# A hybrid retention and attention block in f32: the down projection by seven block products, type by type through a ring of operands

## The chip, the cores and the metric

The kernel runs on one core of one Trainium2 chip. The time is device microseconds of one execution; below stand the median of three executions of the kernel before, and one more that the hardware profiler recorded. PE is the tensor engine (PEld its weight loads), DVE the vector engine, ACT the scalar engine, POOL GpSimd, SP the engine that issues DMAs.

## The reference

All is float32, 1024 tokens by 1024 features, hidden width 2816.

```python
for i in range(DEPTH):
    h = rmsnorm(x, mix_norm_g[i])
    ...
    x = x + jnp.concatenate([ret, att], axis=-1) @ w_o[i]
    h = rmsnorm(x, ffn_norm_g[i])
    x = x + (jax.nn.silu(h @ w_ffn_gate[i]) * (h @ w_ffn_up[i])) @ w_ffn_down[i]
    gate = jax.nn.sigmoid(rmsnorm(x, ple_norm_g[i]) @ w_ple_gate[i])
    x = x + gate * (p[i] @ w_ple_proj[i])
return rmsnorm(x, final_norm_g)
```

The change is in the line with `w_ffn_down` and in what hands it its operands.

## The kernel before

Each engine's program is written out by hand, in six parts (`pe_1` to `pe_6` and so on); counted semaphores tie them together. Every float32 operand of a product is split in two fp32r parts: ACT casts the raw values (the high part), DVE or POOL subtracts it from them (the low part), and a product is three matmuls, high x high, high x low and low x high, each 128x128 weights against 512 columns.

*Gate and up* (`pe_5`, 22 blocks of 128 hidden rows; the first, block 0, in `pe_4` without the scheme). A block multiplies its gate and up weights with the normalised activations by a scheme of seven block products (`ORDER`: A11, S1, S2, A12, S3, S4, A22), each 4 k x 3 = 12 matmuls (L1504 to L1506). The sums S1 to S4 of the weights are made by POOL (`sums`, L1433 to L1441), the parts by ACT (`weight_hi`, L1452) and DVE (`weight_lo`, L1462). Between products ACT copies (L1552, L1567) and DVE adds (L1606 before S3, L1615 before A22). The output is silu(gate) x up: silu at L1576 and L1585 (ACT), the product at L1621 (h1, tokens 512 to 1023) and L1600 (h0, tokens 0 to 511) on DVE. SP stores h1 and h0 to the DRAM scratch `HID` (L1479, L1481) and loads the weights of block j+2 (`sp_gate_up`).

*Down.* The plain product, in 11 groups of two hidden blocks. A group takes from `HID` two rows of 128 x 1024 and two of `w_ffn_down` (`sp_down`, L1496), each split by ACT (`down_hi`, L1654) and DVE (`down_lo`, L1658). PE (`pe_down`, L1672 to L1674) makes 16 outputs, 8 token tiles by 2 halves, of 2 x 3 matmuls, in banks 4 to 7 in turn; DVE adds each to X (`add_down`, through `add_x`, L1250). PE waits before each group until all four low parts are there; the parts of groups 1 to 9 lie in turn in HTH and HTL, those of groups 0 and 10 in WF. DVE makes the parts of the next group between the adds. Ten pieces of the next stage's weights (`sp_piece`, `piece_hi`, `piece_lo`, the first two split on POOL at L1767) come in beside it through two buffers in TMP.

## Time and profile before

| | us |
|---|---|
| median of 3 runs | 1326.9 (1324.6 to 1327.26) |
| profiled execution | 1324.82 |
| its span, first to last instruction | 1323.0 |
| PE busy | 1275.8 |
| DVE, ACT, POOL busy | 669.9, 458.3, 261.0 |
| moved by DMA | 95.07 MB, mean 72 GB/s |
| mean granted TensorE clock | 0.993 |

In the page a line of the costliest groups reads: source line, engine, operation, output <- inputs with their shapes, how often; then busy time and mean of one; then how long the engine stood idle before them and who ended that. Matmuls overlap: the duration of one is longer than the distance from its start to the next one's. The down projection runs from 957 to 1199 us, gate and up from about 545 to 953.5.

### The profile page before, as it was taken

The page shows a single profiled execution, that of the slowest core. Times are in us where ns is not written, and L with a number is a line of the kernel's source. Part 1 is how long each engine was busy: PE and PEld are TensorE (multiplying, and loading weights), DVE is VectorE, ACT ScalarE, POOL GpSimd, SP SyncE. Part 2 cuts the span into 40 slices and gives each one's busy share as a digit, 9 for nine tenths or more (in the row PEclk, how much of TensorE's full clock was granted, in tenths as well). Part 3 has the DMA queues.
Part 4 walks back from the last instruction along what each step waited for, and adds up shares of the span by engine and source line. Part 5 has one row for each costly group of instructions (what it writes and reads, how often), then busy time and mean ns, then how long its engine had stood idle before and what let it go on. Part 6 is the DMA issues. An engine that isn't in the chain of part 4 may idle for free.

```text
span 1323.0 us, 17385 instructions
## 1 busy us (share of the span) xinstructions
PE 1275.8 (96%) x6172; PEld 1074.2 (81%) x6172; DVE 669.9 (51%) x1228; ACT 458.3 (35%) x866; POOL 261.0 (20%) x407
## 2 busy tenths in 40 slices
PE   6999999978998999999999999999899999999997
PEld 6888778877888888878888888888788888888886
DVE  4544444466655326763334333433366777664434
ACT  5732222245656214433333333333221222214322
POOL 2233433331000002352223222322000000000001
PEclk9999999989999999999999999999999999999999
DMA  6411101010011400222332233132143432320002
GB/s 212 124 48 33 49 32 32 0 40 1 0 64 65 143 1 1 64 83 77 96 96 64 80 96 94 58 88 97 66 178 113 135 114 96 105 103 0 1 33 95
DMA packets 88164, 95.07 MB, mean 72 GB/s; under 512 B 4128, under 2 KB 68512, under 8 KB 88096
## 3 DMA queue, kind: packets, MB, share of 16 engines
q1 hardware_dynamic: 87808, 93.65, 22.3%
q8 instruction: 42, 0.69, 0.2%
q10 hardware_dynamic: 288, 0.52, 0.1%
q14 instruction: 26, 0.21, 0.1%
HBM read 78.43 MB, written 15.73 MB: 71 GB/s over the span
## 4 chain that ended last, share of the span: by engine, by line
PE 79%; issue 11%; POOL 5%; DVE 2%; ACT 1%; DMA 1%; POOLq 0%; SPq 0%; ACTq 0%; DVEq 0%
PE PS L1504 10%; PE PS L1505 10%; PE PS L1506 10%; PE PS L1672 6%; PE PS L1673 6%; PE PS L1674 6%; PE PS L882 3%; PE PS L206 3%; PE PS L208 3%; PE PS L207 3%; PE PS L898 3%; PE PS L1982 2%; PE PS L1981 2%; PE PS L1980 2%; PE PS L1991 2%
## 5 line engine op out<-in xcount | busy, mean ns | idle before, releaser
L1250 DVE TENSOR_TENSOR X<-X,PS 128x512 f32<-128x512 f32 x192 | 131.5, 686 | 125.0 <-PE PS L1674 71.8
L206 PE MATMUL PS<-WF,HTH 128*128 128x512 f32 (+1 forms) x448 | 177.0, 395 | 2.5 <-ACT X L340 1.8
L208 PE MATMUL PS<-WF,HTL 128*128 128x512 f32 (+1 forms) x448 | 173.6, 387 | 0.0
L207 PE MATMUL PS<-WF,HTH 128*128 128x512 f32 (+1 forms) x448 | 173.3, 387 | 0.0
L1506 PE MATMUL PS<-HTH,WF 128*128 128x512 f32 x336 | 130.8, 389 | 0.0
L1505 PE MATMUL PS<-HTL,WF 128*128 128x512 f32 x336 | 130.8, 389 | 0.0
L1504 PE MATMUL PS<-HTH,WF 128*128 128x512 f32 x336 | 130.8, 389 | 0.0
L1504 PE MATMUL PS<-WF 128*128 128x512 f32 x252 | 98.2, 390 | 3.1 <-issue 3.1
L206 PEld LDWEIGHTS PS<-WF,HTH 128*128 128x128 f32 x448 | 84.6, 189 | 17.6 <-issue 2.2
L1505 PE MATMUL PS<-WF 128*128 128x512 f32 x252 | 98.1, 389 | 0.0
L1506 PE MATMUL PS<-WF 128*128 128x512 f32 x252 | 98.1, 389 | 0.0
L208 PEld LDWEIGHTS PS<-WF,HTL 128*128 128x128 f32 x448 | 84.3, 188 | 16.2
L207 PEld LDWEIGHTS PS<-WF,HTH 128*128 128x128 f32 x448 | 84.5, 189 | 14.8
L1462 DVE TENSOR_TENSOR WF<-RAW,WF 128x512 fp32r<-128x512 f32 x63 | 47.0, 747 | 96.6 <-ACT WF L1452 96.6
L1506 PEld LDWEIGHTS PS<-HTH,WF 128*128 128x128 f32 x336 | 63.1, 188 | 13.1
L1504 PEld LDWEIGHTS PS<-HTH,WF 128*128 128x128 f32 x336 | 63.1, 188 | 13.0
L1505 PEld LDWEIGHTS PS<-HTL,WF 128*128 128x128 f32 x336 | 63.1, 188 | 13.0
L219 POOL TENSOR_SCALAR ST<-ST 128x1 f32<-128x1 f32 x24 | 5.3, 223 | 335.0 <-ACT TMP L213 222.4
L523 ACT ACTIVATE TMP<-PS,ST 128x384 f32<-128x384 f32 x32 | 18.6, 580 | 142.1 <-PE PS L208 142.1
L597 DVE TENSOR_TENSOR TMP<-TMP,TAB 128x256 f32<-128x256 f32 x64 | 24.4, 423 | 82.2 <-ACT TMP L524 82.2
L1674 PE MATMUL PS<-HTH 128*128 128x512 f32 x160 | 62.3, 389 | 0.0
L1673 PE MATMUL PS<-HTH 128*128 128x512 f32 x160 | 62.3, 389 | 0.0
(234 smaller groups left out, 2659.8 us busy)
## 6 DMA issues: line engine op xcount, KB each, us to landing
RAW<-in_w_ffn_gate SPq DMA_DIRECT2D x22, 512.0 KB, 4.3
RAW<-in_w_ffn_up SPq DMA_DIRECT2D x22, 512.0 KB, 5.5
hid<-TMP SPq DMA_DIRECT2D x44, 256.0 KB, 2.2
RAW<-hid SPq DMA_DIRECT2D x22, 512.0 KB, 3.3
RAW<-in_w_ffn_down SPq DMA_DIRECT2D x22, 512.0 KB, 3.5
X<-in_x SPq DMA_DIRECT2D x16, 512.0 KB, 4.6
RAW<-in_w_in SPq DMA_DIRECT2D x32, 256.0 KB, 3.2
RAW<-in_w_o SPq DMA_DIRECT2D x16, 256.0 KB, 3.4
```

Source lines behind the costliest of these rows:

```text
L206: nc.tensor.matmul(dst, HTH[:, k, tok], w_h, start=(k == 0), stop=False)
L207: nc.tensor.matmul(dst, HTH[:, k, tok], w_l, start=False, stop=False)
L208: last = nc.tensor.matmul(dst, HTL[:, k, tok], w_h, start=False, stop=(k == K - 1))
L882: last = nc.tensor.matmul(dst, a[:, tok], b[:, blk], start=(i == 0), stop=(i == 4))
L1250: nc.vector.tensor_tensor(x, x, src, ALU.add).then_inc(done, 1)
L1462: nc.vector.tensor_tensor(part(name, 1), part_raw(j, name), part(name, 0).bitcast(F32), ALU.subtract).then_inc(f_w_lo, 1)
L1504: nc.tensor.matmul(dst, w_h, m_h, start=(first and k == 0), stop=False, skip_group_check=True)
L1505: nc.tensor.matmul(dst, w_h, m_l, start=False, stop=False, skip_group_check=True)
L1506: last = nc.tensor.matmul(dst, w_l, m_h, start=False, stop=(k == 3), skip_group_check=True)
L1672: nc.tensor.matmul(dst, h_h, w_h, start=(jj == 0), stop=False)
L1673: nc.tensor.matmul(dst, h_h, w_l, start=False, stop=False)
L1674: last = nc.tensor.matmul(dst, h_l, w_h, start=False, stop=(jj == GROUP - 1))
```

## The change

Down is computed by the same kind of scheme as gate and up. The hidden blocks 0 to 19 are taken in five chunks of four: two even blocks and two odd ones as the two halves of the sum's index, tokens 0 to 511 and 512 to 1023 as the halves of the rows, and the two halves of the output's columns. A chunk is seven products, each a step of 4 token tiles x 2 k x 3 = 24 matmuls (`pe_step`), in two sets of four banks; three of the products begin a sum, the other four are added to what stands in the banks, and after each step DVE adds the four banks to one quarter of X (`add_step`, 35 x 4 adds). The last pair of blocks, 20 and 21, is the old group 10 (16 outputs, `pe_down`).

The operands of the row side are seven per pair: e0, o0, o1, e1 and three sums, and one difference takes the place of e1. `row_sums` on POOL makes them when a pair of gate/up blocks is done (four subtractions or additions 128x512), and SP stores them in `HID`, which is now seven types by pair; the last pair has four stores. Buffers for the hidden rows alternate between even and odd blocks (`hidden`), and the waits of silu and of the products for finished stores change with that. Block 0 is stored with its pair.

The operands of the weight side are B11, B21, B22 and four sums T1 to T4 of 128 x (2 x 512), which POOL makes for each chunk from the four quarters of `w_ffn_down` (`moving_sum`). Both operands of a step go through a ring of six places: ACT casts both (`ring_hi`), DVE makes the low part of the weight side (`ring_lo`, three steps ahead, between the second and the third add), POOL that of the row side (`rows_lo`). Step 0 needs one such pair, and `ring_lo` of steps 0 to 2 stands in the last gate/up block. The low parts of the last group are made after the adds of steps 31 to 34. Pieces 0 to 5 of the next stage's weights go through one buffer, GB, in place of two.

Aside from this, three counters of the norms become one, and a semaphore of a table is joined with another's.

```diff
--- before.py
+++ after.py
...
-        HID = nc.dram_tensor("hid", (FF, S), F32, kind="Internal").ap()
+        PAIRS = NB // 2
+        HID = nc.dram_tensor("hid", (7, PAIRS, P, HALF), F32, kind="Internal").ap()
...
+        SUM5 = tmp(1536, HALF)
+        HS1, HS2, HS4 = tmp(0, HALF), tmp(HALF, HALF), tmp(1024, HALF)
+        E01 = tmp(2048, 1024)
+
+        def hidden(j):
+
+            a = 2048 + 1024 * (j % 2)
+            return tmp(a, HALF), tmp(a + HALF, HALF)
 
...
+                elif j == NB - 2:
+                    sp_moving(e, 0, (0, 1))
                 else:
-                    sp_down(e, 0, (0, 1) if j == NB - 2 else (2, 3))
+                    sp_moving(e, 0, (2, 3))
+                    sp_rows(e, 0)
+                    sp_rows(e, 1)
+                    sp_rows(e, 2)
+                sp_store(e, j)
+            for u in range(5, STEPS):
+                sp_rows(e, u)
+                c, q = u // 7, u % 7
+                if q == 6:
+                    sp_moving(e, c + 1, (0,))
+                if c and q == 2:
+                    sp_moving(e, c, (1, 3))
+                if c and q == 3:
+                    sp_moving(e, c, (2,))
+                if u >= 12 and u % 4 == 0:
+                    sp_piece(e, u // 4 - 3)
+            sp_moving(e, CHUNKS, (1, 3, 2))
+
+        def sp_store(e, j):
+            h0, h1 = hidden(j)
+            i = j // 2
+
+            def store(op, src, done):
+                e.dma_start(HID[op, i], src).then_inc(done, 16)
+            if i == PAIRS - 1:
                 e.wait_ge(f_h1, j + 1)
-                e.dma_start(HID[j * P:(j + 1) * P, HALF:S], H1).then_inc(s_h1, 16)
+                store(2 if j % 2 else 3, h1, s_rows)
+                if j % 2:
+                    sp_rows(e, 3)
                 e.wait_ge(f_h0, j + 1)
-                e.dma_start(HID[j * P:(j + 1) * P, 0:HALF], H0).then_inc(s_h0, 16)
-            for g in range(1, NG):
-                for n in range(4):
-                    e.wait_ge(d_lo, 4 * (g - 1) + n + 1)
-                    sp_down(e, g, (n,))
-                if g <= 6:
-                    sp_piece(e, g - 1)
...
-            e.wait_ge(f_h0, j)
-            nc.scalar.activation(SILU0, a, ACT.Silu).then_inc(f_silu0, 1)
+            if pairs:
+                e.wait_ge(s_rows, 48 * pairs)
+                e.wait_ge(f_hs, 4 * pairs if j % 2 else 4 * pairs - 1)
+            nc.scalar.activation(h0, a, ACT.Silu).then_inc(f_silu0, 1)
             if more:
                 weight_hi(e, j + 1, "A12")
                 weight_hi(e, j + 1, "S3")
             else:
-                for n in range(4):
-                    down_hi(e, 0, n)
+                ring_hi(e, 1)
             e.wait_ge(f_prod, upto(j, "S4"))
...
-                e.wait_ge(s_h0, 16 * j)
-                nc.vector.tensor_tensor(H0, SILU0, bank(bank_x(j)), ALU.mult).then_inc(f_h0, 1)
+                h0, _ = hidden(j)
+                nc.vector.tensor_tensor(h0, h0, bank(bank_x(j)), ALU.mult).then_inc(f_h0, 1)
...
+            _, h1 = hidden(j)
+            nc.vector.tensor_tensor(h1, h1, SUM5, ALU.mult).then_inc(f_h1, 1)
             if more:
                 weight_lo(e, j + 1, "S4")
             else:
-                for n in range(4):
...
+        def row_sums(e, i):
+            (e0, e1), (o0, o1) = hidden(2 * i), hidden(2 * i + 1)
+            if i == 0:
+                e.wait_ge(f_t14_lo, 4)
+            else:
+                e.wait_ge(s_row_sums, 64 * i)
+            e.wait_ge(f_h1, 2 * i + 2)
+            nc.gpsimd.tensor_tensor(HS1, e1, o1, ALU.add).then_inc(f_hs, 1)
+            e.wait_ge(f_h0, 2 * i + 1)
+            e.wait_ge(f_hs, 4 * i + 1)
+            nc.gpsimd.tensor_tensor(e1, e0, e1, ALU.subtract).then_inc(f_hs, 1)
+            nc.gpsimd.tensor_tensor(HS2, HS1, e0, ALU.subtract).then_inc(f_hs, 1)
+            e.wait_ge(f_h0, 2 * i + 2)
+            e.wait_ge(f_hs, 4 * i + 3)
+            nc.gpsimd.tensor_tensor(HS4, o0, HS2, ALU.subtract).then_inc(f_hs, 1)
...
                 e.wait_ge(s_g[j % 2], 32 * (j // 2 + 1))
                 sums(e, j, (1, 2, 3, 4))
-
-        HTH_F = HTH[:, :, :].rearrange("p k s -> p (k s)")
...
+        DOWN = (("B11", 0, 0), ("B21", 1, 1), ("T1", 3, 1), ("T2", 4, 0), ("B22", 6, 1), ("T3", 5, 0), ("T4", 2, 0))
+        TARGET = ((0, 0), (0, 0), (1, 1), (0, 1), (0, 1), (1, 1), (1, 0))
+        DOWN_BANK = ((2, 3, 4, 5), (6, 7, 0, 1))
...
+        PLACE = ((0, 0), (0, 1), 8192, (1, 0), 12288, (1, 1))
+        FREED = ("A11", "S1", "S2", "A12", "S3", "S4")
...
+        PLACE_OF = [LATE.get(u, u % 6) for u in range(STEPS)]
...
+        def sp_rows(e, u):
...
+            if u >= 5:
+                e.wait_ge(r_alo, u - 3)
+            c, op = u // 7, DOWN[u % 7][1]
+            done, _ = rows_arrived(u)
+            e.dma_start(as_2(rows_raw(u)), HID[op, 2 * c:2 * c + 2].rearrange("a p n -> p a n")).then_inc(done, 16)
...
+        def sp_moving(e, c, which):
+            w = t_in["w_ffn_down"]
+            for g in which:
+                if c and g == 0:
+                    e.wait_ge(r_t, 4 * c - 3)
+                    e.wait_ge(d_lo, 7 * c - 6)
+                if c and g == 1:
+                    e.wait_ge(r_t, 4 * c)
+                if c and g == 2:
+                    e.wait_ge(d_lo, 7 * c - 1)
+                if c and g == 3:
+                    e.wait_ge(r_t, 4 * c - 1)
+                    e.wait_ge(d_lo, 7 * c - 2)
...
+        def moving_sum(e, c, n):
+            if n == 0:
+                if c == 0:
+                    e.wait_ge(s_row_sums, 64 * (PAIRS - 1))
...
+                    e.wait_ge(d_lo, 7 * c)
...
+                nc.gpsimd.tensor_tensor(T_BUF, raw(2), raw(0), ALU.subtract).then_inc(r_t, 1)
+            if n == 1:
+                moving_arrived(e, c, 3)
+                e.wait_ge(d_lo, 7 * c + 3)
+                nc.gpsimd.tensor_tensor(T_BUF, raw(3), T_BUF, ALU.subtract).then_inc(r_t, 1)
+            if n == 2:
+                e.wait_ge(r_t, 4 * c + 1)
+                nc.gpsimd.tensor_tensor(raw(2), raw(3), raw(2), ALU.subtract).then_inc(r_t, 1)
+            if n == 3:
+                moving_arrived(e, c, 1)
+                e.wait_ge(d_lo, 7 * c + 4)
+                e.wait_ge(r_t, 4 * c + 2)
+                nc.gpsimd.tensor_tensor(T_BUF, raw(1), T_BUF, ALU.subtract).then_inc(r_t, 1)
...
+        def ring_hi(e, u):
+            c, q = u // 7, u % 7
+            before = used_by(u)
+            if before is None:
+                e.wait_ge(f_prod, upto(NB - 1, FREED[u]))
             else:
-                e.wait_ge(f_down, 16 * (g - 1))
-            nc.scalar.copy(down_part(g, n, 0), raw(n)).then_inc(d_hi, 1)
-
...
+            if name[0] == "T":
+                e.wait_ge(r_t, 4 * c + int(name[1]))
+            else:
+                moving_arrived(e, c, {"B11": 0, "B21": 1, "B22": 3}[name])
+            nc.scalar.copy(ring(u, 1, 0), as_2(moving_raw(u))).then_inc(d_hi, 1)
...
+        def ring_lo(e, u):
+            e.wait_ge(d_hi, 2 * u + 1)
+            nc.vector.tensor_tensor(ring(u, 1, 1), as_2(moving_raw(u)), ring(u, 1, 0).bitcast(F32),
                                     ALU.subtract).then_inc(d_lo, 1)
...
+        def rows_lo(e, u):
+            e.wait_ge(d_hi, 2 * u + 2)
+            nc.gpsimd.tensor_tensor(ring(u, 0, 1), as_2(rows_raw(u)), ring(u, 0, 0).bitcast(F32),
+                                    ALU.subtract).then_inc(r_alo, 1)
...
+        def pe_step(e, s):
+            q = s % 7
+            e.wait_ge(d_lo, s + 1)
+            e.wait_ge(r_alo, s + 1)
+            before = same_banks(s)
+            for p in range(4):
...
+                    e.wait_ge(f_h0, NB)
+                dst = bank(DOWN_BANK[DOWN[q][2]][p])
+                for k in range(2):
+                    h_h, h_l = (ring(s, 0, y)[:, k, p * P:p * P + P] for y in range(2))
+                    w_h, w_l = (ring(s, 1, y)[:, k, :] for y in range(2))
+                    nc.tensor.matmul(dst, h_h, w_h, start=(q < 3 and k == 0), stop=False, skip_group_check=True)
+                    nc.tensor.matmul(dst, h_h, w_l, start=False, stop=False, skip_group_check=True)
+                    last = nc.tensor.matmul(dst, h_l, w_h, start=False, stop=(k == 1), skip_group_check=True)
+                last.then_inc(f_down, 1)
...
+        def add_step(e, s, p):
+            q = s % 7
+            late, half = TARGET[q]
...
+                e.wait_ge(f_added, 4 * (s - 1) + p + 1)
+            elif s == 1:
+                e.wait_ge(f_added, p + 1)
...
+        def down_lo(e, n):
...
+        def pe_down(e, more):
+            e.wait_ge(d_lo, STEPS + 4)
             for t in range(T):
...
         def dve_5(e):
...
-            for g in range(NG - 1):
-                for n in range(16):
-                    add_down(e, g, n)
-                    if n % 4 == 1:
-                        down_lo(e, g + 1, n // 4)
-                if 3 <= g <= 6:
-                    piece_lo(e, g - 1)
+            for s in range(STEPS):
+                add_step(e, s, 0)
+                add_step(e, s, 1)
+                if s + 3 < STEPS:
+                    ring_lo(e, s + 3)
+                add_step(e, s, 2)
+                add_step(e, s, 3)
+                if s >= 18 and s % 4 == 2 and s <= 30:
+                    piece_lo(e, (s - 10) // 4)
+                if s >= 31:
+                    down_lo(e, s - 31)
 
...
```

## Rows read from the trace of the kernel before

**Rows 1.** The page: busy time of each engine, share of the span.

```profile
PE 1275.8 (96%) x6172; PEld 1074.2 (81%) x6172; DVE 669.9 (51%) x1228; ACT 458.3 (35%) x866; POOL 261.0 (20%) x407
```

**Rows 2.** One source line: count, ns min/median/max, first and last start.

```profile
L1672 PE MATMUL PS<-HTH x160: 388/389/390, 980.5 to 1175.6; 128*128 128x512 f32 x160
```

**Rows 3.** Timeline at block 21's end: start, us, engine, line.

```profile
952.24 4.62 DVE L1658 TENSOR_TENSOR WF<-RAW,WF 128x1024 fp32r<-128x1024 f32 x4
...
953.30 0.39 PE L1506 MATMUL PS<-WF 128*128 128x512 f32 x1
...
957.01 0.47 PE L1672 MATMUL PS<-WF 128*128 128x512 f32 x1 [3.33 <-DVE WF L1658]
...
959.68 0.63 PE L1673 MATMUL PS<-WF 128*128 128x512 f32 x1
...
960.11 0.63 PE L1674 MATMUL PS<-WF 128*128 128x512 f32 x1
...
961.41 0.39 PE L1672 MATMUL PS<-WF 128*128 128x512 f32 x1
```

**Rows 4.** Stretches: busy time by engine, PEclk (granted clock), DMA share, GB/s.

```profile
957.00:962.00 5.00, 4.99 (x15) 4.03 (x16) 1.54 (x3) 0.48 (x1) 0.00 (x0) 0.66 0.77 242
...
567.00:570.00 3.00, 0.10 (x1) 0.13 (x2) 3.00 (x4) 1.73 (x3) 2.83 (x2) 1.00 0.00 0
...
570.00:574.00 4.00, 4.00 (x18) 3.32 (x19) 4.00 (x3) 0.63 (x1) 3.56 (x3) 1.00 0.14 52
```

**Rows 5.** Timeline at the end of group 9, PE and DVE.

```profile
1171.98 0.39 PE L1674 MATMUL PS<-HTH 128*128 128x512 f32 x1
...
1172.41 0.69 DVE L1250 TENSOR_TENSOR X<-X,PS 128x512 f32<-128x512 f32 x1 [0.67 <-PE PS L1674]
...
1173.77 0.69 DVE L1250 TENSOR_TENSOR X<-X,PS 128x512 f32<-128x512 f32 x1 [0.67 <-PE PS L1674]
...
1174.38 1.22 DVE L1658 TENSOR_TENSOR WF<-RAW,WF 128x1024 fp32r<-128x1024 f32 x1
...
1175.51 0.68 DVE L1250 TENSOR_TENSOR X<-X,PS 128x512 f32<-128x512 f32 x1
```

**Rows 6.** Source lines: ns min/median/max, first and last start.

```profile
L1658 DVE TENSOR_TENSOR HTH<-RAW,HTH x20: 1218/1220/1225, 962.6 to 1152.6; 128x1024 fp32r<-128x1024 f32 x20
...
L1654 ACT CAST HTH<-RAW x20: 1037/1048/1057, 961.5 to 1135.9; 128x1024 fp32r<-128x1024 f32 x20
...
L1767 POOL TENSOR_TENSOR WF<-TMP,WF x2: 2397/2398/2400, 985.7 to 1007.4; 128x1024 fp32r<-128x1024 f32 x2
...
L1438 POOL TENSOR_TENSOR TAB<-RAW x21: 1287/1288/1742, 545.9 to 911.7; 128x512 f32<-128x512 f32 x21
```

**Rows 7.** Timeline in block 1, PE, POOL and DVE.

```profile
566.46 0.39 PE L1506 MATMUL PS<-HTH,WF 128*128 128x512 f32 x1
...
566.94 1.72 POOL L1441 TENSOR_TENSOR TAB<-RAW,GB 128x512 f32<-128x512 f32 x1
...
567.46 1.75 DVE L1462 TENSOR_TENSOR WF<-RAW,WF 128x512 fp32r<-128x512 f32 x1
...
569.13 0.67 DVE L1615 TENSOR_TENSOR TMP<-TMP,PS 128x512 f32<-128x512 f32 x1
...
569.90 0.47 PE L1504 MATMUL PS<-WF 128*128 128x512 f32 x1 [3.06 <-issue]
```

**Rows 8.** Timeline of a steady stretch, DVE, PE and ACT.

```profile
799.32 0.69 DVE L1621 TENSOR_TENSOR TMP<-TMP 128x512 f32<-128x512 f32 x1 [1.95 <-ACT TMP L1585]
...
801.21 0.39 PE L1504 MATMUL PS<-HTH,WF 128*128 128x512 f32 x1
...
807.33 0.63 ACT L1452 CAST WF<-GB 128x512 fp32r<-128x512 f32 x1
...
809.63 0.70 DVE L1606 TENSOR_TENSOR PS<-TMP,PS 128x512 f32<-128x512 f32 x1 [0.96 <-PE PS L1506]
```

**Rows 9.** DMA issues: count, KB each, median us to landing.

```profile
RAW<-hid SPq DMA_DIRECT2D x22, 512.0 KB, 3.3
```

More of the change, by code:

```diff
@@ L1465, in sp_5 @@
         def sp_5(e):
-            for q in range(2):
-                e.wait_ge(f_h1 if q else f_h0, 1)
-                e.dma_start(quarter(HID[0:P, :], q), two(Z_H[q])).then_inc(s_h1 if q else s_h0, 16)
             e.wait_ge(f_t14_lo, 8)
@@ L1606, in dve_block @@
             nc.vector.tensor_tensor(y, SUM5, x, ALU.add).then_inc(f_u4, 1)
+            if not more:
+                ring_lo(e, 0)
             if j == 1:
@@ L1624, in dve_block @@
             else:
-                for n in range(4):
-                    down_lo(e, 0, n)
+                ring_lo(e, 2)
             hidden_0(j)
@@ L1656, in down_lo @@
-        def down_lo(e, g, n):
-            e.wait_ge(d_hi, 4 * g + n + 1)
-            nc.vector.tensor_tensor(down_part(g, n, 1), raw(n), down_part(g, n, 0).bitcast(F32),
-                                    ALU.subtract).then_inc(d_lo, 1)
-        def pe_down(e, g, more=None):
-            e.wait_ge(d_lo, 4 * g + 4)
+                if j % 2 == 0:
+                    row_sums(e, j // 2 - 1)
+            moving_sum(e, 0, 0)
+            for u in range(STEPS):
+                c, q = u // 7, u % 7
+                if c and q == 1:
+                    moving_sum(e, c, 0)
+                if q in (3, 4, 5):
+                    moving_sum(e, c, q - 2)
+                rows_lo(e, u)
+                if u in (14, 18):
+                    piece_lo(e, (u - 14) // 4)
@@ new lines, in build, with used_by, ring @@
+        LATE = {30: 0, 31: 1, 32: 3, 33: 5, 34: 0}
+        PLACE_OF = [LATE.get(u, u % 6) for u in range(STEPS)]
+        def used_by(u):
+            return max((v for v in range(u) if PLACE_OF[v] == PLACE_OF[u]), default=None)
+        def ring(u, which, y):
+            place = PLACE[PLACE_OF[u]]
+            if type(place) is tuple:
+                r, late = place
+                k = 4 * r + 2 * which
+                return (HTL if y else HTH)[:, k:k + 2, late * HALF:late * HALF + HALF]
+            a = place + 2048 * which + 1024 * y
+            return WF[:, a:a + 1024].rearrange("p (k n) -> p k n", k=2)
@@ L1784, in sp_piece @@
             if z < 6:
[L1785 removed]
+                e.wait_ge(e_lo, z)
             else:
[L1787 removed]
+                e.wait_ge(d_lo, STEPS + 4)
             half, c = (z - 2) // 4, (z - 2) % 4
```

238 lines of the change are left out of this document (151 added, 87 removed).

## The prediction, made before the changed kernel had run

> **What bounds the kernel now.** I read the page's busy times first: PE is busy 96% of the span, DVE 51%, ACT 35%, POOL 20% [rows 1]. The tensor engine sets the time almost everywhere, so a change that removes matmuls pays where the others keep up. The next view is the one line of the down projection's matmuls. A matmul lasts 389 ns there, but they overlap, so the duration is not the price. The price is the distance of two starts: the first of group 1 starts at 980.5 and the last row of the same line in group 9 at 1175.6 [rows 2]. Nine groups hold 9 x 96 = 864 matmuls, and the last L1672 is the 862nd, so 195.1 / 861 = 0.2266 us each. A group of 96 takes 21.75 us, a gate/up block of 7 x 12 = 84 takes 19.03 us. Between 980.5 and 1175.6 PE never waits.
>
> Third, the seam between gate/up and down. The last gate/up matmul starts at 953.30, the next would start at 953.53, and the first of down starts at 957.01, released by DVE L1658 [rows 3]: DVE makes all four low parts of group 0 (4.62 us from 952.24) before PE may start anything. That is a gap of 3.48 us. Behind it matmuls start 0.43 us apart until about 960.9 [rows 3], with a granted clock of 0.66 over those 5 us [rows 4], which is a stretch at 1.2 in place of 2.4 GHz. Group 1 starts at 980.5 where 953.53 + 21.75 = 975.28 was due. The seam costs 5.2 us in all: 3.5 of gap and 1.7 of slow clock.
>
> **The change part by part.** A step is one block product: 4 token tiles x 2 k x 3 = 24 matmuls, 24 x 0.2266 = 5.44 us. Five chunks of four hidden blocks take 35 steps, 840 matmuls, where groups 0 to 9 had 960. Group 10 stays as it was, 96.
> *Matmuls removed:* 120 x 0.2266 = 27.2 us, all on the path, since these were back to back. Matmul shapes stay 128x128 by 512, so does the pace.
>
> *The old seam goes:* step 0 needs one low part from DVE and one from POOL, and both are made inside block 21. Let B be the start of block 21. SP stores block 20, then issues the two moving loads and rows 0 to 2 at about B+3.5; a 512 KB load lands in 3.3 us [rows 9]; five of them queued take perhaps until B+10. ACT's two casts (2 x 1.05) and POOL's subtract (2.40) [rows 6] end near B+14.5; PE needs them at B+19. Its banks 2 and 3 are free, 4 and 5 wait for block 20. So 5.2 us are saved, both gap and slow clock. What is late next is step 2. T2 is formed by POOL after the low rows of step 2 (B+24.4), cast by B+25.6, and DVE waits for it within step 0 with two adds behind the wait. DVE then splits it (1.22) and adds, and reaches the first add of step 1 by B+28.8; PE needs that at B+29.9. Cost 0, at most about 1.5 us if DVE is held up once more.
>
> *A new seam:* DVE runs down_lo(3) after the last add of step 34, and PE starts group 10 only behind it. From the old rows: an add starts 0.43 us after the start of the output's last matmul (1171.98 to 1172.41), a split 0.61 us after the add before it (1173.77 to 1174.38) [rows 5], it lasts 1.22 [rows 6], and PE starts 0.15 after DVE's end (956.86 to 957.01) [rows 3]. Sum 2.41, less the 0.23 to the next start: 2.2 us lost. Whether the clock falls behind it: the gap before 569.90 was 3.2 us beyond the pace and the stretch after it ran at 1.00 [rows 4, 7]; the one before 957.01 was 3.48 and it fell [rows 4]. Ours is shorter than both, so I take 0; the bound is the 1.7 us of the other.
>
> *DVE in a step:* four adds, 0.61 to 0.69 us each, and one split of 1.13 to 1.22 [rows 5, 6], about 3.7 of 5.44 us; before it was 3.7 for four outputs too. The pieces of the gate weights add two 512-wide operations in four of the 35 steps. PE's only close wait on DVE is between two neighbouring steps in the same banks (add of tile p against the same tile a step later), which leaves DVE about 3.2 us to be late. The last piece (piece_lo(5), at step 30) waits for ACT's cast of step 34 and of the piece, about 3.6 us into step 31; add_step of step 31 is behind it, and PE asks for that only at step 33. Hidden.
> *ACT:* two casts, 2.1 us a step [rows 6].
>
> *POOL:* per chunk seven low rows and four operand sums, 11 operations 1024 wide at 2.40 us [rows 6] = 26.4 us of 38.1. The ring runs up to four steps ahead of PE. I followed one chunk: with moving_sum 1 as the first (it waits for the low part made in the middle of step 7c-1), the low rows of step 7c+3 are ready about 7 us after step 7c starts against 16.3 needed, those of step 7c+8 after 27 against 43.5. No wait on PE. Two pieces in chunk 2 make it 13 operations, 31.2 us, still inside.
>
> *The shared port.* In rows where both read two operands in SBUF at once, each is longer: DVE's 512-wide split took 1.75 us while POOL's sum took 1.72 [rows 7], against 688 to 693 ns and 1288 ns (medians) [rows 6, 8]; an add that reads PSUM took 0.67 at such a time [rows 7]. So only ring_lo is touched, by about 1.1 us, and POOL's operation by up to 0.45. At 1.35 times, a POOL operation of 2.40 becomes 3.24 and a chunk 35.6 us, still under 38.1; DVE's step becomes 4.8 us, under 5.44. Cost 0.
> The Trainium skill (SBUF — State Buffer, Who interferes with whom) says that the pair is held for a whole instruction and that the loser blocks fully; the measured 1.1 us of a 1.29 us operation agrees nearly. Applied to a 2.40 us operation, this is the second rival.
>
> *SP and DMA:* seven 256 KB stores a pair in place of four, and 512 KB of rows a step. Loads are 512 KB x (1 + 4/7) in 5.44 us, about 150 GB/s, where 957 to 962 moved 242 [rows 4]. In SP's order the row loads stand behind waits for d_lo and e_lo, and each still has three steps to spare. The two first stores of block 0 move into pair 0; nobody waits for them.
>
> *Row sums in gate/up:* POOL gains four 512-wide operations per pair, put ahead of the sums for the next odd block. They start when h1 of the odd block is there (799.32 + 0.69, while the next block starts at 801.21, so B-1.2) [rows 8]. At 1.29 plus a gap of 0.17 the four end at B+4.6, then S1 is ready at B+5.9 and S2 at B+7.3. ACT casts S1 at B+6.1 now (807.33) [rows 8]: just in time. DVE's split of S1 stands before the sum L1606, which runs at B+8.4 (809.63) and which PE needs at four products, B+10.9. Cost 0 by this; if all POOL operations take 1.74 (the maximum in rows 6), S1 comes at B+8.5, L1606 ends at B+11.7 and PE loses 0.9 us in ten blocks, 9 us. I take 0, since only a few of DVE's operations meet each burst.
> *The counted semaphores* of the norms (one in place of two) and the single buffer of the pieces change no order that PE waits on: 0, plus or minus 0.3 us.
>
> **The sum.** 27.2 + 5.2 - 2.2 = 30.2 us. From the profiled execution, 1324.8 us (span 1323.0 and 1.8 around it): 1294.6. The median of the runs is 1326.9, 2.1 above it; from that it would be 1296.7. I forecast 1296.
>
> **The rivals.**
> 1. *The row sums push S1's split past L1606* in even blocks: up to 9 us back, about 1303. For it: the margin is 2.5 us and a stall of that kind is in the trace, before 569.90, where DVE and POOL worked at once and L1615 came late [rows 7]. Against it: DVE has only four SBUF-only operations there.
> 2. *DVE becomes the bound in down,* held for a whole POOL operation at each split: a chunk is 28 x 0.61 + 7 x (1.13 + 2.40) = 41.8 us against 38.1, five times 3.7 = 18.6 us back, 1313. Against it: POOL is idle 30% of the time, and the splits fall into free time as well.
> 3. *Slower than before: POOL sets the pace of down.* From 3.46 us per operation (38.1 / 11) POOL is later than PE, and from (38.1 + 6.0) / 11 = 4.0 us the whole gain is gone. At 4.2 us a chunk takes 46.2, 40.5 us back: 1335. For it: POOL's work in down grows from 2 operations to 57, all of them now between a load and PE. Against it: 2.40 was measured with DVE at work, and the worst factor seen gives 3.24.
> 4. *The seven products don't shorten PE's work,* because stalls between steps eat them in small pieces (late rows, T2 at the chunk's start): half the 27.2 us, 1294.6 + 13.6 = about 1308.
>
> **How the numbers follow.** Forecast (1291 to 1300) 0.73, rival 1 0.11, rival 2 0.04, rival 3 0.04, rival 4 0.08. The range goes from 1291 (all seams free, a run 2 us low) to 1308, which leaves out rivals 2 and 3 and half of rival 4. A measurement can tell about 0.2% (2.7 us) from no change. Faster 0.95, same 0.01, slower 0.04.
>
> **What would show it.** PE's down matmuls from about 953.5 with no gap behind block 21, at a clock of 1.00, where 0.66 stands now [rows 4]; 936 of them, starts 0.2266 apart; a gap of about 2.2 us before group 10, released by DVE's down_lo; group 10 starting near 953.5 + 190.3 + 2.2 = 1146; POOL near 2.4 to 3.2 us per 1024-wide operation and busy some 70% in down; PE waits below 1 us in blocks 2, 4, 6. Wrong would be a PE waiting for POOL between steps, starts further apart, or a seam that stays.

## Result and profile after

The kernel after takes 1311.5 us, the median of four runs (1309.6 to 1314.9), where the kernel before takes 1326.9 on the same chip. The ratio is 0.9893, with a 95% interval of 0.988 to 0.9906: faster by 14 us, with an interval of 12.5 to 16. The forecast was 1296, about 30 us less than before, with 1308 as the range's upper end. The direction was right, the size was twice too large. The profiled execution took 1310.6 us, its span is 1308.5; that of before was 1323.0.

The page of the kernel after, its span and its busy times (before: [rows 1]):

```profile
span 1308.5 us, 17340 instructions
PE 1254.4 (96%) x6052; PEld 1053.1 (80%) x6052; DVE 715.9 (55%) x1203; ACT 488.5 (37%) x896; POOL 482.2 (37%) x502
```

PE issues 120 matmuls fewer and is busy 21.4 us less, but the span lost only 14.5. POOL is busy 221 us more. The removed work is gone, and waits have come in its place. The next view is PE's timeline in the kernel after (start, us, then the operation; in brackets the idle time before it and its releaser), at block 21's end, which [rows 3] shows for before:

```profile
954.30 0.39 PE L1533 MATMUL PS<-WF 128*128 128x512 f32 x1
954.53 0.39 PE L1863 MATMUL PS<-HTH 128*128 128x512 f32 x1
954.76 0.39 PE L1864 MATMUL PS<-HTL,HTH 128*128 128x512 f32 x1
```

L1863 is the first matmul of down, 0.23 us behind the last of gate/up. The old seam is gone, gap and slow clock both. The same view from there to the seam before group 10 has these places:

```profile
1034.45 0.50 PE L1863 MATMUL PS<-WF 128*128 128x512 f32 x1 [0.70 <-DVE X L1252]
...
1067.57 0.47 PE L1863 MATMUL PS<-WF 128*128 128x512 f32 x1 [1.01 <-DVE X L1252]
...
1112.14 0.39 PE L1865 MATMUL PS<-HTH,HTL 128*128 128x512 f32 x1
1117.30 0.77 PE L1863 MATMUL PS<-WF 128*128 128x512 f32 x1 [4.77 <-DVE X L1252]
1117.86 0.63 PE L1864 MATMUL PS<-WF 128*128 128x512 f32 x1
1118.29 0.63 PE L1865 MATMUL PS<-WF 128*128 128x512 f32 x1
...
1157.72 0.39 PE L1865 MATMUL PS<-HTH,HTL 128*128 128x512 f32 x1
1160.03 0.75 PE L1906 MATMUL PS<-WF 128*128 128x512 f32 x1 [1.92 <-DVE WF L1890]
1160.57 0.63 PE L1907 MATMUL PS<-WF 128*128 128x512 f32 x1
```

The 840 matmuls of the 35 steps run from 954.53 to 1157.72, 203.2 us. At 0.2267 each, 839 distances are 190.2. So 13.0 us were lost between steps: 4.9 in the gap before 1117.30 and 2.5 in the slow clock behind it (matmuls 0.43 apart until 1122.6); 4.0 in four gaps of 0.86, 1.62, 1.17 and 0.39, before 1034.45, 1047.18, 1067.57 and 1070.81; 1.5 in distances that are a little longer, most of it in a dozen of about 0.1 each. All the gaps are released by DVE's add L1252. The seam before group 10 cost 2.1 of gap and 1.7 of slow clock. Block 1, which the change hardly touches, cost 4.5 where it had cost 3.3: its gap is shorter than before (2.85 against 3.21), but this time the clock fell behind it. With these the account closes: 27.2 removed + 5.2 of old seam - 13.0 - 3.8 - 1.2 = 14.4 us, and the spans differ by 14.5.

Granted clock and DMA share of the kernel after, by stretch (busy times of PE, PEld, DVE, ACT and POOL, then PEclk, DMA share and GB/s):

```profile
953.00:958.00 5.00, 5.00 (x24) 4.14 (x23) 3.48 (x5) 1.50 (x2) 3.42 (x2) 1.00 0.62 210
1096.00:1102.00 6.00, 6.00 (x27) 4.73 (x26) 6.00 (x8) 0.00 (x0) 4.12 (x2) 1.00 0.98 353
1102.00:1108.00 6.00, 6.00 (x27) 4.78 (x26) 6.00 (x9) 2.01 (x2) 0.00 (x0) 1.00 0.93 344
1108.00:1114.00 6.00, 4.53 (x21) 3.41 (x19) 1.62 (x3) 3.22 (x4) 5.91 (x3) 1.00 0.01 3
1114.00:1120.00 6.00, 2.70 (x7) 2.18 (x8) 5.95 (x7) 0.01 (x1) 2.32 (x2) 0.64 0.36 97
```

The first line is the seam's place at full clock (0.66 in [rows 4]). The others are the time around the 4.9 us gap: the DMA engines are full for 12 us and then nearly idle, DVE is busy without a break for these 12 us and then waits, POOL stands from 1100 to 1108 and is then busy. That is the picture of one late thing passed from engine to engine, and it can be followed backwards. DVE in the kernel after, around the gap:

```profile
1108.36 1.27 DVE L1252 TENSOR_TENSOR X<-X,PS 128x512 f32<-128x512 f32 x2
1114.05 2.51 DVE L182 SCALAR_TENSOR_TENSOR WF<-GB,GK,WF 128x512 fp32r<-128x512 f32 x2 [4.42 <-ACT WF L179]
1116.48 1.27 DVE L1252 TENSOR_TENSOR X<-X,PS 128x512 f32<-128x512 f32 x2
```

The adds that PE needs stand behind a piece of the gate weights (L182), and that waits for ACT's cast of it. ACT and POOL:

```profile
1110.78 1.05 ACT L1829 CAST HTH<-TMP 128x1024 fp32r<-128x1024 f32 x1 [4.77 <-POOL TMP L1803]
...
1112.68 1.33 ACT L179 ACTIVATE WF<-GB,GK 128x512 fp32r<-128x512 f32 x2
```

```profile
1108.09 2.61 POOL L1803 TENSOR_TENSOR TMP<-RAW 128x1024 f32<-128x1024 f32 x1 [7.97 <-DMA RAW<-in_w_ffn_down]
```

ACT's cast of the piece stands behind the cast of the operand sum T1 of step 30, ACT waits for POOL, which forms T1 in L1803, and POOL for a weight load. SP's queue in the same kernel (start and duration of the issue):

```profile
1083.09 0.36 SPq L1765 DMA_DIRECT2D TMP<-hid  x1
1094.53 0.37 SPq L2024 DMA_DIRECT2D GB<-in_w_ple_gate  x1
...
1095.97 1.26 SPq L1783 DMA_DIRECT2D RAW<-in_w_ffn_down  x2
1097.27 0.48 SPq L1765 DMA_DIRECT2D TMP<-hid  x1
1097.88 0.50 SPq L1783 DMA_DIRECT2D RAW<-in_w_ffn_down  x1
```

SP did nothing for 11 us and then issued everything at once; the last of these weight loads lands 10 us after its issue, at the end of the full stretch above. What SP waited for ended at 1094.50, on DVE:

```profile
1088.77 5.73 DVE L182 SCALAR_TENSOR_TENSOR WF<-GB,GK,WF 128x512 fp32r<-128x512 f32 x2 [1.08 <-ACT WF L179]
```

That is the split of the piece before, whose buffer the next piece's load (L2024) needs. It took 5.73 us for two 512-wide operations. So the chain goes from a slow DVE operation through SP's order to the loads, and back to DVE.

Why DVE is slow shows in two lines of one moment, DVE and POOL in the kernel after:

```profile
1043.11 3.42 DVE L1836 TENSOR_TENSOR HTL<-RAW,HTH 128x1024 fp32r<-128x1024 f32 x1
1046.46 2.47 DVE L1252 TENSOR_TENSOR X<-X,PS 128x512 f32<-128x512 f32 x4
1048.85 3.38 DVE L1836 TENSOR_TENSOR HTL<-RAW,HTH 128x1024 fp32r<-128x1024 f32 x1
```

```profile
1043.04 2.40 POOL L1810 TENSOR_TENSOR RAW<-RAW 128x1024 f32<-128x1024 f32 x1
1045.41 3.37 POOL L1841 TENSOR_TENSOR HTL<-TMP,HTH 128x1024 fp32r<-128x1024 f32 x1
```

DVE's split starts 0.07 us after a POOL operation and ends 1.09 us after that one's end, where a split alone takes 1.22: it stood for nearly the whole of it. The next POOL operation then takes 3.37 in place of 2.40, 0.97 more, about the rest of the split. From one split's start to the next one's DVE's step takes 5.74 us here, against PE's 5.44. Not every step is like this: of the 35 splits in L1836, 18 last over 1.5 us, and their mean is 2.15.

### The profile page after: what moved, and what is told of

Read it like the earlier page. It is cut to its first block, busy times and chain, and to the rows that moved or that the text cites. A ratio compares the mean times of both kernels' runs of the same rounds, so it can differ in the third digit from the quotient of the medians.

```text
span 1308.5 us, 17340 instructions
## 1 busy us (share of the span) xinstructions
PE 1254.4 (96%) x6052; PEld 1053.1 (80%) x6052; DVE 715.9 (55%) x1203; ACT 488.5 (37%) x896; POOL 482.2 (37%) x502
## 4 chain that ended last, share of the span: by engine, by line
PE 69%; issue 13%; POOL 8%; DVE 4%; DMA 2%; ACT 2%; POOLq 0%; SPq 0%; ACTq 0%; DVEq 0%
PE PS L1532 10%; PE PS L1533 10%; PE PS L1531 10%; PE PS L204 3%; PE PS L205 3%; PE PS L206 3%; PE PS L880 3%; PE PS L896 3%; PE PS L2217 2%; PE PS L2216 2%; PE PS L2215 2%; PE PS L1863 2%; PE PS L1864 2%; PE PS L1865 2%; PE PS L2226 2%
## 5 line engine op out<-in xcount | busy, mean ns | idle before, releaser
L1252 DVE TENSOR_TENSOR X<-X,PS 128x512 f32<-128x512 f32 x172 | 110.7, 679 | 77.9 <-PE PS L206 52.6
L1464 DVE TENSOR_TENSOR WF<-RAW,WF 128x512 fp32r<-128x512 f32 x63 | 69.5, 1105 | 81.9 <-ACT WF L1454 81.9
L1863 PE MATMUL PS<-HTH 128*128 128x512 f32 x200 | 78.2, 391 | 0.0
L1864 PE MATMUL PS<-HTL,HTH 128*128 128x512 f32 x200 | 77.9, 389 | 0.0
L1865 PE MATMUL PS<-HTH,HTL 128*128 128x512 f32 x200 | 77.9, 389 | 0.0
L1672 POOL TENSOR_TENSOR TMP<-TMP 128x512 f32<-128x512 f32 x10 | 16.1, 1606 | 157.2 <-DVE TMP L1656 157.2
```

Of the source, the lines that this page charges most:

```text
L1252: nc.vector.tensor_tensor(x, x, src, ALU.add).then_inc(done, 1)
L1464: nc.vector.tensor_tensor(part(name, 1), part_raw(j, name), part(name, 0).bitcast(F32), ALU.subtract).then_inc(f_w_lo, 1)
L1863: nc.tensor.matmul(dst, h_h, w_h, start=(q < 3 and k == 0), stop=False, skip_group_check=True)
L1864: nc.tensor.matmul(dst, h_h, w_l, start=False, stop=False, skip_group_check=True)
L1865: last = nc.tensor.matmul(dst, h_l, w_h, start=False, stop=(k == 1), skip_group_check=True)
```

## Experiments

All are edits of the kernel after. The gaps named are those beyond the pace of 0.2267 in PE's timeline from 541 to 1192 us of the profiled execution. Experiments 1 to 4, 5 to 8 and 9 to 12 each ran on one chip, beside runs of the kernel before; times of different groups are compared by their ratio to it.

**1. The pieces' loads leave SP's queue.**

```diff
-                if u >= 12 and u % 4 == 0:
-                    sp_piece(e, u // 4 - 3)
...
                 ring_hi(e, u)
+                if u >= 13 and u % 4 == 1:
+                    sp_piece(e, (u - 13) // 4)
```

The first place is SP's program, the second ACT's.

> The changed kernel with one edit: the loads of pieces 0 to 5 of the next stage's weights are issued by ACT (after its casts of steps 13, 17, 21, 25, 29, 33) in place of SP, whose queue then holds no wait for a finished piece. Two theories of the 12 us that PE loses between steps. Theory A (shared port): DVE's splits are each held for a whole POOL operation, its adds come late, and PE waits for them. A expects the splits of ring_lo to stay near their mean of 2.2 us, the small gaps before steps 15, 17 and 20 (0.9, 1.6, 1.2 us) to stay, and a time within 3 us of 1311.5. Theory B (order of the loads): SP stands in the queue for a piece while row and weight loads are behind it, so that a burst of loads comes late and DVE stands before the piece's split. B expects no load of w_ffn_down that takes over 6 us to land, the gap of 4.9 us before step 28 and the slow clock behind it (2.4 us) gone, and 1303 to 1305.

Measured: 1302.9 us, ratio 0.9829 (0.9812 to 0.9845), 8.5 us less than the kernel after. The 4.9 us gap and the slow clock behind it (7.4 together) are gone; two short gaps there, 1.59 and 0.69, are left:

```profile
1109.53 0.50 PE L1861 MATMUL PS<-HTH 128*128 128x512 f32 x1 [1.43 <-DVE X L1252]
...
1113.07 0.47 PE L1861 MATMUL PS<-WF 128*128 128x512 f32 x1 [0.53 <-DVE X L1252]
```

The splits are no faster than before (mean of all 35 in L1834 2.35 us, against 2.15), and the piece's split takes 5.73 us as before. So the standing queue was the cause of the long gap, though the port is not relieved. Between the steps 5.2 us are lost in place of 13.0. The expectation had the gaps before steps 15, 17 and 20 stay if the port made them. That before step 20 stayed (1.14), those before 15 and 17 (0.86 and 1.62) went: they too hung on the loads.

**2. POOL's row splits go to DVE.** DVE makes the seven low rows of a chunk itself, POOL keeps the sums.

```diff
-                rows_lo(e, u)
...
-            nc.gpsimd.tensor_tensor(ring(u, 0, 1), as_2(rows_raw(u)), ring(u, 0, 0).bitcast(F32),
+            nc.vector.tensor_tensor(ring(u, 0, 1), as_2(rows_raw(u)), ring(u, 0, 0).bitcast(F32),
...
                 add_step(e, s, 3)
+                if s + 3 < STEPS:
+                    rows_lo(e, s + 3)
...
```

> The changed kernel with one edit: the low part of the row side is made by DVE, not by POOL (in a step behind the fourth add; those of steps 0 to 2 in and behind block 21). POOL keeps the four sums of a chunk. Theory A (shared port): the splits that DVE has now are held in few cases only, mean of ring_lo below 1.5 us against 2.2; DVE works 28 x 0.61 + 14 x 1.13 = 32.9 us of a chunk's 38.1, so it keeps up although it does more, and the gaps before steps 15, 17 and 20 go: 1302 to 1307. Theory B (order of the loads): the gap before step 28 stays at 4 to 5 us, since the piece's wait stands in SP's queue as before, and the time stays at 1307 to 1312. If POOL's port is no matter, DVE has simply 1.2 us a step more to do and the time rises above 1315.

Measured: 1309.7 us, 0.9884 (0.9867 to 0.99), so about 1 us, within the uncertainty. Splits by DVE, by its source line:

```profile
L1839 DVE TENSOR_TENSOR HTL<-RAW,HTH x14: 1209/1214/3291, 945.7 to 1135.3; 128x1024 fp32r<-128x1024 f32 x14
```

The median is 1.21 us where the same group of the kernel after has 3.03, so it is POOL's operations that lengthen DVE's. The gain doesn't come: 11.5 us are lost between the steps, with a new gap of 3.0 before step 2 and one of 2.0, with a slow clock behind it, before step 28. DVE has a second split in every step, and T1 waits for its load as before (POOL stands 90.6 us in five such waits, in part because it has less other work). Which of these makes each gap was not followed.

**3. POOL's 1024-wide operations in two halves.** The same work for sums and row splits, and a split can be held for half as long. The two pieces that POOL splits (L2002 of the kernel after) stay whole. `sub_halves` is a helper that subtracts columns 0 to 511 and then 512 to 1023:

```diff
-                nc.gpsimd.tensor_tensor(T_BUF, raw(2), raw(0), ALU.subtract).then_inc(r_t, 1)
+                sub_halves(T_BUF, raw(2), raw(0)).then_inc(r_t, 1)
...
```

> The changed kernel with one edit: each 1024-wide operation of POOL in the down stage (low parts of rows, sums of weights) is two of 512. Theory A in the form that the port is held for one instruction: the longest split of DVE falls from 3.4 us to about 1.2 + 1.1 = 2.3, the mean from 2.2 to about 1.7; DVE gains some 0.5 us a step and the gaps before steps 15, 17 and 20 shrink to under half: 1306 to 1309. In the form that the two share bandwidth: splits as long as now, no gain, 1311 to 1313 (POOL loses about 0.15 us an operation). Theory B (order of the loads): the gap before step 28 stays.

Measured: 1313.8 us, 0.9908 (0.9882 to 0.9934): nothing gained.

```profile
L1842 DVE TENSOR_TENSOR HTL<-RAW,HTH x14: 1215/1226/2390, 947.2 to 1140.9; 128x1024 fp32r<-128x1024 f32 x14
```

The longest split fell from 3.42 to 2.39, the median from 3.03 to 1.23. The 2.39 is not beside a half: POOL was then splitting a piece, whole (2.42 us from 1024.89), and beside halves the longest is 2.00. How long a half can hold a split shows in the kernel of experiment 8, DVE and POOL:

```profile
1118.22 2.33 DVE L1838 TENSOR_TENSOR HTL<-RAW,HTH 128x1024 fp32r<-128x1024 f32 x1
```

```profile
1116.93 1.29 POOL L1844 TENSOR_TENSOR HTL<-TMP,HTH 128x512 fp32r<-128x512 f32 x1
1118.18 3.53 POOL L1794 TENSOR_TENSOR RAW<-RAW 128x512 f32<-128x512 f32 x2
```

The split starts 0.04 us behind a half and takes 1.1 more than alone, nearly the 1.29 of a half; behind a whole operation it took 2.2 more, nearly its 2.40. So the hold is for one POOL instruction, long or short. The time didn't follow: 17.0 us are lost between the steps, and the clock fell behind all three long gaps. DVE in this kernel at the first of them, and POOL:

```profile
1037.66 1.22 DVE L1842 TENSOR_TENSOR WF<-TMP,WF 128x1024 fp32r<-128x1024 f32 x1 [6.14 <-ACT WF L1835]
```

```profile
1033.97 2.53 POOL L1798 TENSOR_TENSOR TMP<-RAW 128x512 f32<-128x512 f32 x2 [6.66 <-DMA RAW<-in_w_ffn_down]
```

PE's gaps are 3.5, 4.8 and 3.0 us. The first is this one, where T1 is late; in the second and third DVE stands 5.0 and 4.2 us for a piece's cast, as in the kernel after. So the late loads do their harm here though the port is relieved.

**4. The seam before group 10.** DVE makes the low parts of group 10 between two adds of steps 32 to 34 and not behind the last add.

```diff
-                        e.wait_ge(f_added, N_DOWN - 2 + n if n < 2 else N_DOWN)
+                        e.wait_ge(f_added, N_DOWN - 1 + n if n < 2 else N_DOWN)
...
+                if s >= 32:
+                    down_lo(e, s - 31)
                 add_step(e, s, 2)
                 add_step(e, s, 3)
...
-                if s >= 31:
-                    down_lo(e, s - 31)
+                if s == 31:
+                    down_lo(e, 0)
```

> The changed kernel with one edit: the low parts 1 to 3 of the last group are made between the second and the third add of steps 32, 33 and 34, in the place that ring_lo leaves empty there, and no longer behind the fourth add. The new seam is expected to vanish: the gap of 2.1 us before group 10 and the stretch at the lower clock behind it (ten matmuls at 0.43 in place of 0.23 us, 1.9 us). All theories expect 1307 to 1308, 4 us under the changed kernel; if only the gap goes and the clock falls anyway, 1309.5.

Measured: 1307.1 us, 0.9856 (0.9837 to 0.9875), 4.4 us less by the medians (4.9 by the ratios). The seam runs through:

```profile
1155.00:1164.00 9.00, 9.00 (x41) 7.24 (x40) 5.28 (x8) 1.15 (x2) 0.74 (x2) 1.00 0.60 201
```

Gap and slow clock were 3.8 us in the profile of the kernel after.

**5. Weight loads earlier in SP's order.** The other way to undo the late loads: the pieces stay on SP, and the three moving loads of a chunk are issued at its second step.

```diff
-                if c and q == 2:
-                    sp_moving(e, c, (1, 3))
-                if c and q == 3:
-                    sp_moving(e, c, (2,))
+                if c and q == 1:
+                    sp_moving(e, c, (1, 3, 2))
```

> The changed kernel with one edit: in SP's queue the three weight loads of a chunk (B21, B22, B12) stand behind the row load of its second step, not behind those of its third and fourth. The piece's wait stays in SP's queue. Theory B' (row loads that wait for POOL stand ahead of the weight loads, T1 comes late and DVE stands before its split, with adds behind it): POOL's idle time before the first sum of a chunk falls from 23 us to under 12, DVE's waits for ACT within ring_lo go, and PE's gaps before steps 15 and 17 shrink: 1308 to 1310. Theory B (only the piece's wait in the queue matters): no change, within 1 us of 1311.5, the gap before step 28 stays near 5 us. Theory A (shared port): no change.

Measured: 1300.3 us, 0.981 (0.9794 to 0.9826), 11 us less. The largest gain that any theory expected was 3.5 us (1308), a clear miss: I had taken the piece's wait for what mattered and the weight loads' place for a detail. Gaps of 0.95, 1.34, 0.40 and 1.59 remain, and no long one. Between the steps 5.1 us are lost, the same as in 1; in this profiled execution the clock also stayed up before group 10 (1.7 us), which is most of its lead over 1. POOL's wait for the weights fell from 36.0 to 18.4 us, of which the first chunk's, before down begins, is some 13 in both. The piece waits as before, but behind it there are now only row loads, which have slack. What counts is thus not that the piece waits, but what stands behind it.

**6 and 7. Together.** Experiment 6 is 1 with 4, and 7 is 1 with 4 and 5.

> The changed kernel with the edits of e1_pieces_act (pieces issued by ACT) and of e4_seam (last low parts made earlier). These touch different stalls, so the gains should add: 8.6 and 4.4 us off 1311.5 give 1298.5. If the time is above 1301, the two share a cause that I haven't seen. What is left against the 1294.6 of the prediction is then four gaps of 0.4 to 1.6 us between steps and the slow clock in block 1.

> e6_act_seam and the earlier weight loads of e5_loads. Theory B' expects the gaps that follow a wait of DVE for a piece or a split to shrink from 3.8 us in all to under 2: 1296 to 1297.5. Theory A (what is left is DVE held by POOL, two steps out of three at 5.9 us in place of 5.44) expects no change against e6_act_seam, 1298 to 1299.

Measured: 1298.7 us, 0.9809 (0.9785 to 0.9833), and 1299.8 us, 0.9807 (0.979 to 0.9823). The seam's gain adds to that of the pieces (6 is 4.1 us under 1 by the medians, 2.7 by the ratios). The early weight loads bring nothing that the intervals show once the pieces are off SP's queue: 1 and 5 remove the same delay.

**8. With the halves of experiment 3 as well.**

> e7_act_seam_loads and POOL's 1024-wide operations in halves, as in e3_halves. With the late loads gone, the shared port is what is left: splits fall from a mean of 2.2 to 1.6 us, DVE is no longer later than PE, and the four gaps between steps go (3.8 us in all): 1294 to 1296. If POOL's longer operations (2.55 to 3.55 us a pair) make the sums later than that gains, 1297 to 1300.

Measured: 1297.6 us, 0.9793 (0.9777 to 0.981), with one gap of 0.76 between steps, where 3.7 us were lost in 7 and 1.1 are here; its block 1 had lost 3.9 us of gap, and slow clock behind it. Against 7 it is 2.2 us by the medians, with overlapping intervals. The expectation, 1294 to 1296, was missed by 1.6.

**9 and 10. Early loads and seam, the pieces on SP; then with halves.** 9 is 5 with 4; 10 adds 3.

> The changed kernel with the earlier weight loads (e5_loads) and the earlier last low parts (e4_seam); the pieces stay on SP. e5_loads alone took 11.3 us off, e4_seam 4.4. Added, 1311.5 - 15.7 = 1295.8; if the 1300.3 of e5_loads was a low draw, up to 1298. Were the piece's wait in SP's queue a cause of its own, apart from what stands behind it, this kernel would be slower than e7_act_seam_loads (1299.8); the theory that only the weight loads behind it matter expects no difference, within 2 us.

> e9_loads_seam with POOL's 1024-wide operations in halves. In e3_halves that edit alone gained nothing (1313.8), as the late loads hid it. Theory: with the loads in time the shared port is what is left, and this kernel is 1.5 to 3 us under e9_loads_seam, with at most one gap over 0.5 us between steps. If halves never pay, it is at or above e9_loads_seam.

Measured: 1300.1 us, 0.9808 (0.9791 to 0.9825), and 1296.9 us, 0.9778 (0.9762 to 0.9794). 9 is the same as 7, so with the weight loads in time it doesn't matter on which queue the pieces are. It was expected at 1295.8 to 1298 and came 2 us above: against 5 alone the medians show next to nothing for the seam. The profiled execution of 5 had its end gap of 2.08 but no slow clock behind it, which can be half of the reason if its other executions were like it; the rest stays open within the intervals. The halves, worth nothing in 3, are worth 3.1 us here (0.0030 of ratio, which is 4 us; the intervals still overlap by 0.0003). Two gaps are left between its steps, 1.77 and 0.78, where at most one was expected.

**11. POOL's row splits cut short.** POOL makes the low part of a row tile on 2 x 32 columns of 2 x 512; the rest of that work is left out. The loads, their waits and all other work stay.

```diff
-            nc.gpsimd.tensor_tensor(ring(u, 0, 1), as_2(rows_raw(u)), ring(u, 0, 0).bitcast(F32),
-                                    ALU.subtract).then_inc(r_alo, 1)
+            nc.gpsimd.tensor_tensor(ring(u, 0, 1)[:, :, 0:32], as_2(rows_raw(u))[:, :, 0:32],
+                                    ring(u, 0, 0)[:, :, 0:32].bitcast(F32), ALU.subtract).then_inc(r_alo, 1)
```

> The changed kernel with part of the computation left out: POOL's low part of the rows is made for 2 x 32 of 2 x 512 columns, all waits and counts as they are. The port is then almost free of POOL, and POOL has 35 x 2.2 us less to do. If the late loads came from SP's order alone, the 4.9 us gap before step 28 and the waits of POOL for w_ffn_down stay, and the time is 1304 to 1308. If the late loads were themselves a result of DVE being held by POOL (DVE late, the piece's split late, SP held), all gaps between steps go: 1298 to 1300 (the seam's 2.1 us and its slow clock stay).

Measured: 1297.1 us, 0.9777 (0.9761 to 0.9794), 14.4 us less by the medians. No gap between steps is left at all, only the one before group 10 (2.08, with the slow clock) and block 1. DVE's splits and POOL's wait in this kernel:

```profile
L1836 DVE TENSOR_TENSOR HTL<-RAW,HTH x14: 1219/1220/2085, 943.5 to 1120.2; 128x1024 fp32r<-128x1024 f32 x14
```

```profile
POOL TMP L1803 <- DMA RAW<-in_w_ffn_down: 43.5, 5, 12.9
```

That wait is 36.0 us in the kernel after, but it doesn't say that the loads are as late here: POOL has 35 x 2.2 us less to do and stands sooner. SP's issue of the last chunk's weight loads, and the first matmul of step 28, which follows the long gap in the kernel after:

```profile
1082.82 1.25 SPq L1783 DMA_DIRECT2D RAW<-in_w_ffn_down  x2
1084.12 0.47 SPq L1765 DMA_DIRECT2D TMP<-hid  x1
1084.63 0.56 SPq L1783 DMA_DIRECT2D RAW<-in_w_ffn_down  x1
```

```profile
1105.81 0.39 PE L1863 MATMUL PS<-WF 128*128 128x512 f32 x1
```

The last of these loads goes out 21.2 us before step 28 starts. In the kernel after it went out at 1097.88, 14.5 us before step 28 was due (1117.30 less the gap of 4.9). In each of the last four chunks the third weight load lands 1.2 to 2.0 steps sooner, counted in PE's steps: at 4.1, 11.5, 18.4 and 26.0, against 5.8, 13.5, 20.0 and 27.2. The reason is in the change: a row load waits in SP's queue for POOL's low part of an earlier row (`r_alo`), and a piece's load for DVE. So of the two outcomes that the expectation names the second came, and all 13.0 us hang on POOL's 35 row splits. By which way is not shown: the edit frees the port, gives POOL time and brings the loads forward, all at once.

**12. All of it, and block 1.** Experiment 8, and in block 1 DVE makes the sum SUM5 (L1648; L1615 in the kernel before) before its splits of S2 and A12.

```diff
-            if more:
+            if more and j > 1:
                 weight_lo(e, j + 1, "S2")
                 weight_lo(e, j + 1, "A12")
...
             nc.vector.tensor_tensor(SUM5, SUM5, x, ALU.add).then_inc(f_c22, 1)
+            if j == 1:
+                weight_lo(e, j + 1, "S2")
+                weight_lo(e, j + 1, "A12")
```

> e8_act_seam_loads_halves with one more edit, in gate/up: in block 1 DVE makes the sum L1615 of the kernel before (PE waits for it before A22) ahead of its splits of S2 and A12, not behind them. The gap of 3.2 to 3.9 us in block 1, which is in both kernels, should go, with the slow clock that follows it in some runs: 1292.5 to 1294.5 against 1297.6. No theory of the down stage predicts a change there.

Measured: 1293.1 us, 0.9753 (0.9737 to 0.977), 33 us faster than before. The stretch of block 1, and from its timeline the PE waits between steps and before group 10:

```profile
564.00:576.00 12.00, 12.00 (x55) 9.94 (x54) 8.18 (x10) 5.43 (x10) 9.81 (x7) 1.00 0.29 110
```

```profile
1135.63 0.47 PE L1870 MATMUL PS<-HTH 128*128 128x512 f32 x1 [0.62 <-DVE X L1252]
...
1141.49 0.46 PE L1913 MATMUL PS<-WF 128*128 128x512 f32 x1 [0.17 <-DVE X L1252]
```

These two, 0.77 and 0.32 beyond the pace, are nearly all that is left of the 21.3 us (4.5 + 13.0 + 3.8) that the kernel after loses between 541 and 1192.

## Why the prediction was half right

**Right.** The 120 matmuls were worth 27.2 us: the pace stayed 0.2267, with fp32 shapes unchanged. The old seam of 5.2 us went whole, as worked out from B, and step 2 didn't wait for T2. The gap before group 10 was forecast at 2.2 and is 2.1, released by down_lo. The row sums in gate/up cost nothing: behind block 1 and up to 954.5 no distance of two matmuls in PE's timeline is more than 0.1 us above the pace, so rival 1 did not come. Nor did rival 3: POOL's 1024-wide operations take 2.34 to 3.44 us, 2.75 in the mean where the estimate was 3.24, and POOL doesn't set the pace of the chunks.

**"The shared port", wrong by its size, and "Cost 0" with it.** The step took +1.1 us per split from a row where the POOL operation was 512 wide [rows 7], and carried that figure to operations 1024 wide. The hold is not a constant but lasts up to the length of the other instruction: +2.2 at most beside 2.40 (3.42 against 1.22), +1.1 beside 1.29 (experiments 3 and 8). Where two splits in a row are held DVE's step is 5.74 us and not 4.8, above PE's 5.44, where the prediction had slack. This is the mechanism of rival 2, which had a chance of 0.04; it decides only in those steps where the splits fall together (the mean split is 2.15), and by itself it costs little: with the loads in time 3.7 us are lost between the steps (7), and halving POOL's operations leaves 1.1 (8), so about 2.6, not 18.6. Its larger part is what it does to the loads, as below. The Trainium skill (SBUF — State Buffer, Who interferes with whom) says that a DVE instruction with two SBUF inputs contends with a GpSimd instruction that reads SBUF, and of the shared pair, there for DVE's two-port modes, that whoever issues first has it for the whole instruction while the other fully blocks; the trace agrees for two SBUF inputs, with 3.42 behind 2.40 and 2.33 behind 1.29. It was in the prediction and given the wrong weight, since "agrees nearly" in a 512-wide row can't tell a constant from a whole instruction.

**"SP and DMA", "each still has three steps to spare", wrong.** This is the step of the forecast that failed most. It counted the slack of the row loads and of nothing else. It did not ask what is queued behind the piece's load. That load waits for a buffer which DVE frees, and the three weight loads of the last chunk stand behind it (the one that T1 needs comes last). When DVE's split took 5.73 us, SP stood, the loads came in one burst at 353 GB/s, T1 was late, and through ACT's queue the lateness came back to DVE, which stood 4.4 us with adds behind it. That is 7.4 of the 13.0 us. Experiments 1 and 5 remove it in two ways from the side of the queue (2.3 and 1.6 us of gaps are left there) and bring the loss between the steps from 13.0 to 5.2 and 5.1; 11 removes it from the side of POOL. The gaps before steps 15 and 17, 2.5 us, went with the order of the loads too, so some 8 of the 13.0 hang on it.

**"The last piece ... Hidden", wrong for the one before it.** The prediction checked piece 5 at step 30 and let it stand for all. The gap comes from piece 4, which has the same form at step 26: ACT casts it behind T1 of step 30, and T1 was late. The sum over engines ("3.7 of 5.44") could not show this; only the order of the four queues does.

**The new seam's clock, a bound taken at the wrong end.** The prediction compared gap lengths and took 0 with a bound of 1.7. The clock fell and it cost 1.7; experiment 4 brings gap and clock back together, 4.4 us. That it fell in the profiled execution was a toss: behind the same gap it stayed up in three of six kernels (last section). And behind block 1's gap the clock fell too, 1.2 us net, which no step of the change explains.

**Which account stands.** 30.2 forecast, less 13.0 between steps, less 1.6 for the clock at the new seam, less 1.2 in block 1, gives 14.4. These 14.4 are of the two profiled executions; by the medians the gain is 15.4. Rival 4 (half of the gain eaten in small pieces) named the size, 1308, but not the form: more than half of the loss is one event.

## What to carry to other kernels

For each instruction that waits, write down what is queued behind it on its engine or queue, up to the first thing that has no slack; a load with time to spare is no cover for the load behind it. Price a contended resource by the length of the instruction that holds it, and split the long ones once nothing else is late. When two delays hide each other, undoing one alone (3) can show nothing where beside the other it shows 3 us (10, at the edge of the intervals): try them in pairs before either is called harmless.

## What the runs showed of the chip

The length of a gap didn't decide whether the clock fell behind it. In block 1 every kernel but 12 has a gap. It was followed by matmuls 0.43 apart after 1.95 us (11), 2.37 (5), 2.59 (1), 2.85 (after), 2.96 (3), 3.78 (7), 3.92 (8) and 3.93 (2), and by none after 2.27 (9), 2.48 (6), 2.76 (10), 3.21 (before) and 3.53 (4). The same gap of 2.08 us before group 10 was followed by a slow stretch in the kernel after, in 1 and in 11, and by none in 2, 3 and 5. Two stretches of equal code, experiments 11 and 9 in block 1:

```profile
568.00:573.00 5.00, 4.76 (x14) 3.80 (x15) 2.20 (x5) 0.32 (x1) 3.37 (x3) 0.66 0.14 52
```

```profile
570.00:575.00 5.00, 4.36 (x19) 3.64 (x20) 3.59 (x6) 0.67 (x2) 2.97 (x3) 1.00 0.14 52
```

So at these two places the clock fell in 11 of 19 profiled executions, one of each kernel, at a cost of 1.5 to 1.7 us each time (2.9 once). A forecast for gaps of 2 to 4 us like these should count about half of that for each, and single profiles can differ by 1.7 us for no other reason. What decides it stays open.
